# A hybrid decoder block on eight cores: first loads, row norm, gate, softmax and projections rearranged

### What does this kernel compute?

```python
h = rms_norm(x, g_mix); proj = h @ w_in          # 1024 -> 3584 = rq rk rv rg sq sk sv, 512 each
rq, rk = rotary(rq), rotary(rk) * 128**-0.5      # 4 retention heads of 128
ro = rms_norm(chunkwise_retention(rq, rk, rv))   # chunks of 128, a state carried between chunks
ro = ro * silu(rg)                               # the gate
sq, sk = rms_norm(sq), rms_norm(sk)              # 8 stick-breaking heads of 64
z = (sq @ sk.T) / 8                              # strictly causal
w = exp(log_sigmoid(z) + reverse_cumsum(log_sigmoid(-z)))    # the sum excludes its own column
x = x + concat(ro, w @ sv) @ w_out
xq = rms_norm(rms_norm(x, g_xattn) @ w_xq)       # 4 heads of 256, against 256 memory tokens
x = x + softmax(xq @ xk.T / 16) @ xv @ w_xo
x = x + square(relu(rms_norm(x, g_mlp) @ w_up)) @ w_down     # 1024 -> 4096 -> 1024
```

### Which lines change?

1. **First loads.** Positions, frequencies and the first two blocks of x are issued ahead of the other eleven constants. The end of the rotary table (job `rt`) comes after tile 0's fronts, and its rows for tiles 0 and 1 are copied on VectorE, not through DRAM. The stores to scratch (`ws`) become jobs of SP's list; the pieces of `w_in` are asked for as sk rk rv sv rq rg sq.
2. **Row norm.** The front becomes `fs` (square with sum, VectorE), `fr` (logarithm and exponential, ScalarE) and `fh` (scaling, VectorE); likewise `ofs`, `ofr`, `ofh` and `hfs`, `hfr`, `hfh` in the cross parts. GpSimd has no part in it. `front_chain` ties the fronts of the next tile to the `sv` jobs.
3. **Gate and softmax.** VectorE copies `rg` out of PSUM, ScalarE works on the copy (`rgs`), VectorE multiplies later. The softmax scores are copied out too (two buffers), the exponential runs in place, the products go to four half buffers, and `pt` is cut in halves of 4 transposes. `xq`, `xs`, `pt` and `xa` alternate.
4. **Retention.** An own tile's list is rk, rq, rv, and then rg, sk, sq, sv alternating with the retention jobs.
5. **Weights.** The ring's slots are shifted, WO is loaded behind the last `sq` of tile 7, WQ and WX behind its last `sv`, each with its own semaphore. The memory's keys and values still follow the drain.
6. **MLP.** TensorE does the up matmuls of the next slice ahead of the down matmuls of this one.

```diff
-EVEN_PIECES = ['sk', 'rk', 'rv', 'sv']
-OWN_PIECES = ['sk', 'sq', 'rg', 'rk', 'rq', 'rv', 'sv']
+EVEN_PIECES = ['rk', 'rv', 'sk', 'sv']
+OWN_PIECES = ['rk', 'rq', 'rv', 'rg', 'sk', 'sq', 'sv']
...
+def slot_of(q):
+    return (q + 2) % 3
...
+def front_chain(m, at, nxt):
+    put = []
+    i0, i1, i2, i3 = at
+    put += [(i0 - 2, ('fs', nxt, 0)), (i0 - 1, ('fr', nxt, 0)), (i0, ('fh', nxt, 0)), (i1, ('ft', nxt, 0))]
+    put += [(i0 - 1, ('fs', nxt, 1)), (i0, ('fr', nxt, 1)), (i1, ('fh', nxt, 1)), (i2, ('ft', nxt, 1))]
+    if nxt != MEMT:
+        put += [(i1, ('fs', nxt, 2)), (i2, ('fr', nxt, 2)), (i3, ('fh', nxt, 2)), (i3 + 1, ('ft', nxt, 2))]
+        put += [(i2, ('fs', nxt, 3)), (i3, ('fr', nxt, 3)), (i3 + 1, ('fh', nxt, 3)), (i3 + 2, ('ft', nxt, 3))]
+    for i, key in put:
+        a = min(i, len(m) - 1)
+        m[a][1].append((i - a, key))
...
+        ret = []
         for h in range(4):
-            for k in range(3):
-                m.append((('sc', T, h, k), []))
+            ret += [(('sc', T, h, k), []) for k in range(3)]
             if h:
-                m.append((('ro', T, h - 1), [(3, ('ron', T, h - 1)), (5, ('rom', T, h - 1))]))
-        m.append((('kv', T), []))
-        m.append((('ro', T, 3), [(2, ('ron', T, 3)), (4, ('rom', T, 3))]))
+                ret.append((('ro', T, h - 1), [(3, ('ron', T, h - 1)), (5, ('rom', T, h - 1))]))
+        ret.append((('kv', T), []))
+        ret.append((('ro', T, 3), [(3, ('ron', T, 3)), (5, ('rom', T, 3))]))
+        m = proj['rk'] + proj['rq'] + proj['rv']
+        late = proj['rg'] + proj['sk'] + proj['sq'] + proj['sv']
+        for i, x in enumerate(late):
+            m.append(x)
+            m.append(ret[i])
+        m.append(ret[16])
+    elif T == 0:
+        m = proj['sk'] + proj['rk'] + proj['rv'] + proj['sv'] + [(('kv', T), [])]
     else:
-        m.append((('kv', T), []))
+        m = proj['rk'] + proj['rv'] + proj['sk'][:2] + [(('kv', T), [])] + proj['sk'][2:] + proj['sv']
+    if nxt is not None:
+        front_chain(m, [i for i, (k, _) in enumerate(m) if k[0] == 'sv'], nxt)
...
+        d = ((0, 1, 2, 3), (0, 1, 2, 3), (0, 1, 1, 2), (0, 0, 0, 0))[b]
+        m.append((('wo', o, b, 1), [(x, (k, o, b)) for x, k in zip(d, ('ofs', 'ofr', 'ofh', 'oft'))]))
+    xq = [(('xq', o, d), [(1 if d == 3 else 2, ('xst', o, d // 2))] if d % 2 else []) for d in range(8)]
+    xs = [[(('xs', o, b, hp), [(1, ('xe', o, b, hp)), (2, ('xn', o, b, hp))]) for b in range(4)] for hp in range(2)]
+    pt = [[(('pt', o, b, hp), []) for b in range(4)] for hp in range(2)]
...
+    m += xq[:4]
     for b in range(4):
-        for hp in range(2):
-            m.append((('xs', o, b, hp), [(0, ('xe', o, b, hp)), (0 if b == 3 and hp else 1, ('xn', o, b, hp))]
-                      + ([((3, 3, 2, 0)[b], ('pt', o, b))] if hp else [])))
-    for d in range(8):
-        m.append((('xa', o, d), []))
+        m += [xq[4 + b], xs[0][b]]
+    for b in range(4):
+        m += [pt[0][b], xs[1][b]]
+    for b in range(4):
+        m += [xa[b], pt[1][b]]
+    m += xa[4:]
...
+    ('open', None, [('fs', 0, 0), ('fs', 0, 1), ('fr', 0, 0), ('fr', 0, 1), ('fh', 0, 0), ('fh', 0, 1), ('ft', 0, 0), ('ft', 0, 1),
+                                ('fs', 0, 2), ('fs', 0, 3), ('fr', 0, 2), ('fr', 0, 3), ('fh', 0, 2), ('fh', 0, 3), ('ft', 0, 2), ('ft', 0, 3),
+                                ('rt', 0)]
...
+            if k == ('sv', 0, 0):
+                res += [('ws', p) for p in ('sk', 'rk', 'rv', 'sv', 'rq', 'rg', 'sq')]
...
+            if k == LAST_RING:
+                res.append(('ow', 0))
+            if k == ('sv', 7, 3):
+                res.append(('ow', 1))
...
+        sp.dma_start(out=posi, in_=posd).then_inc(sm['const_ld'], 16)
+        sp.dma_start(out=invf, in_=invfd).then_inc(sm['const_ld'], 16)
+        for b in range(2):
+            sp.dma_start(out=XT[b][:], in_=x_rows(0, b)).then_inc(sm['x_ld%d' % b], 16)
...
-                pool.dma_start(out=WO, in_=w_out_v).then_inc(sm['ow_ld'], 16)
-                pool.dma_start(out=WQ, in_=w_xq_v).then_inc(sm['ow_ld'], 16)
...
-                pool.dma_start(out=WX, in_=w_xo_v).then_inc(sm['ow_ld'], 16)
...
+        elif kind == 'ow' and key[1] == 0:
+            full(pool, LAST_RING)
+            pool.dma_start(out=WO, in_=w_out_v).then_inc(sm['wo_ld'], 16)
+        elif kind == 'ow' and key[1] == 1:
+            full(pool, ('sv', 7, 3))
+            pool.wait_ge(sm['rot_done'], len(ROT))
+            pool.dma_start(out=WQ, in_=w_xq_v).then_inc(sm['wq_ld'], 16)
+            pool.dma_start(out=WX, in_=w_xo_v).then_inc(sm['wx_ld'], 16)
...
+        mlp_pe_up(pe, 0)
         for c in range(8):
-            wb = c % 2
-            pe.wait_ge(sm['wu_ld%d' % wb], 32 * (c // 2 + 1))
...
+            if c < 7:
+                mlp_pe_up(pe, c + 1)
+            mlp_pe_down(pe, c)
...
-            act.activation(out=dst, in_=src, func=AF.Square, accum_out=st[:, s0:s0 + 1]).then_inc(ss, 1)
...
+            x = SG[(T // 2) % 2][:, key[2], :]
+            k = me.inc(act.activation(out=SIGB, in_=x, func=AF.Exp, scale=-1.0))
...
+                ins = act.activation(out=PBf[n % 2][:, h, :], in_=PBf[n % 2][:, h, :], func=AF.Exp, scale=st[:, c:c + 1],
+                                     bias=st[:, s0 + 2 + h:s0 + 3 + h], accum_out=st[:, s0 + 4 + h:s0 + 5 + h])
+            ins.then_inc(sm['x_p'], 1)
...
+            if kind == 'fs':
+                dve.wait_ge(sm['x_ld%d' % (f % 2)], 16 * (f // 2 + 1))
+                if f >= 2:
+                    full(dve, FT_BY[f - 2])
+                dve.scalar_tensor_tensor(out=HB[f % 2], in0=XT[f % 2], scalar=1.0, in1=XT[f % 2], op0=ALU.mult, op1=ALU.mult,
+                                         accum_out=st[:, s0:s0 + 1]).then_inc(sm['f_ss'], 1)
+            else:
+                dve.wait_ge(sm['f_rs'], f + 1)
+                dve.tensor_scalar(out=HB[f % 2], in0=XT[f % 2], scalar1=st[:, s0 + 2:s0 + 3], scalar2=None,
+                                  op0=ALU.mult).then_inc(sm['f_hb'], 1)
...
+            dve.tensor_copy(out=SG[o % 2][:, h, :], in_=bank(b)).then_inc(free, 1)
...
+            dve.tensor_tensor(out=SG[o % 2][:, h, :], in0=SG[o % 2][:, h, :], in1=SIGB, op=ALU.mult).then_inc(sm['sg_done'], 1)
...
+            if n >= 2:
+                dve.wait_ge(sm['x_pb'], n - 1)
+            dve.tensor_copy(out=PBf[n % 2], in_=bank(b).rearrange("p (h m) -> p h m", h=2))
+            dve.tensor_reduce(out=st[:, s0:s0 + 2], in_=bank(b).rearrange("p (h m) -> p h m", h=2), axis=AX.X,
+                              op=ALU.max).then_inc(free, 1)
```

More of the change, by code:

```diff
@@ new lines, in pe_program, with mlp_pe_up @@
+            mlp_pe_down(pe, c)
+    def mlp_pe_up(pe, c):
+        wb = c % 2
+        pe.wait_ge(sm['wu_ld%d' % wb], 32 * (c // 2 + 1))
+        for n in range(16):
+            g = 16 * c + n
+            j, t4 = n // 4, n % 4
+            if g >= 4:
+                pe.wait_ge(sm['f_rel'], g - 3)
+            for kc in range(8):
+                ins = pe.matmul(bank(g % 4), WUc[wb][:, kc, j * 128:(j + 1) * 128], hmT[:, t4, kc, :],
+                                start=kc == 0, stop=kc == 7)
+            ins.then_inc(sm['f_up'], 1)
```

348 lines of the change are left out of this document (161 added, 187 removed).

### What does the profiler show before the change?

How to read it: one execution, slowest core, us unless ns; L and a number is a source line. 1 busy time by engine, 2 the same in 40 slices (tenths; PEclk the granted TensorE clock), 3 DMA queues, 4 the chain that set the end, 5 groups by cost and what they waited for, 6 DMA issues and landing times.

```text
span 2291.5 us, 30157 instructions; the slowest of 8 cores (2271.5 to 2291.5 us)
## 1 busy us (share of the span) xinstructions
PE 1758.6 (77%) x9032; PEld 672.0 (29%) x9032; DVE 910.0 (40%) x1452; ACT 1291.9 (56%) x1828; POOL 475.8 (21%) x399
## 2 busy tenths in 40 slices
...
GB/s 166 233 42 51 28 109 53 106 38 97 56 54 62 129 37 56 37 38 1 160 25 1 28 65 19 1 85 8 1 71 132 58 166 38 38 37 38 38 15 147
DMA packets 53737, 146.95 MB, mean 64 GB/s; under 512 B 5200, under 2 KB 26704, under 8 KB 46928
## 3 DMA queue, kind: packets, MB, share of 16 engines
...
## 4 chain that ended last, share of the span: by engine, by line
PE 59%; ACT 12%; issue 9%; DVE 8%; DMA 4%; POOL 4%; another core or an unknown queue 1%; SPq 1%; DVEq 0%; ACTq 0%; POOLq 0%
PE ps L771 10%; PE ps L782 10%; PE ps L831 6%; PE ps L1058 5%; PE ps L821 5%; PE ps L1036 4%; PE ps L1069 3%; PE ps L948 3%; PE ps L1051 2%; ACT s_PR L1160 2%; ACT s_AM L1236 2%; DMA s_PR<-w_xo 2%; PE ps L1080 2%; PE ps L1002 2%; PE ps L937 2%
## 5 line engine op out<-in xcount | busy, mean ns | idle before, releaser
L1547 DVE CAST s_AM<-ps 128x512 bf16<-128x512 f32 (+3 forms) x304 | 197.1, 648 | 472.3 <-PE ps L1069 470.9
L1230 ACT ACTIVATE s_AM<-s_AM 128x1024 bf16<-128x1024 f32 (+2 forms) x320 | 315.3, 985 | 0.4
L1225 ACT ACTIVATE s_AM<-ps 128x1024 f32<-128x1024 f32 (+3 forms) x256 | 241.1, 942 | 112.5 <-PE ps L1036 55.5
L1236 ACT ACTIVATE s_AM<-ps 128x1024 bf16<-128x1024 f32 (+3 forms) x256 | 240.7, 940 | 104.9 <-PE ps L1058 98.8
L1300 DVE TENSOR_TENSOR s_PR<-ps,s_PR 128x512 f32<-128x512 f32 x256 | 176.3, 691 | 285.6 <-PE ps L782 257.8
L782 PE MATMUL ps<-s_AM,s_KV 128*128 128x512 bf16 x1024 | 222.3, 379 | 14.5 <-ACT s_KV L1138 14.5
L1136 ACT ACTIVATE s_PR<-ps 128x512 f32<-128x512 f32 x128 | 76.4, 597 | 269.3 <-PE ps L771 269.0
L771 PE MATMUL ps<-s_KV,s_AM 128*128 128x512 bf16 x1024 | 225.0, 382 | 1.7 <-DVEq L1290 1.7
L1058 PE MATMUL ps<-s_AM,s_negU 128*128 128x512 bf16 (+3 forms) x640 | 200.5, 398 | 0.5 <-ACT s_AM L1230 0.3
L831 PE MATMUL ps<-s_PR 128*128 128x512 bf16 x672 | 185.9, 390 | 14.8 <-DVE s_PR L1402 8.5
L727 POOL TENSOR_SCALAR s_PR<-s_PR,s_st 128x1024 bf16<-128x1024 f32 x32 | 91.0, 2844 | 471.2 <-ACT s_st L1164 471.2
...
## 6 DMA issues: line engine op xcount, KB each, us to landing
...
```

What stands on the lines that cost most here:

```text
L1225: act.activation(out=Ebuf[t % 2][:, :, cs], in_=zwide(t, cs), func=AF.Exp, **kw).then_inc(sm['a_E'], 1)
L1230: act.activation(out=Lb[t % 2][:, :, cs], in_=Ebuf[t % 2][:, :, cs], func=AF.Ln, bias=1.0).then_inc(sm['a_L'], 1)
L1236: act.activation(out=wT[t % 2][:, :, cs], in_=zwide(t, cs), func=AF.Exp, **kw).then_inc(sm['a_w'], 1)
L1547: dve.tensor_copy(out=CSb[t % 2][:, cs], in_=bank(5)[:, cs]).then_inc(sm['a_cs'], 1)
```

### What were the times without the change?

| | |
|---|---|
| median of 3 runs | 2281.89 us (2281.68 to 2468.29) |
| profiled execution | 2293.35 us |
| its span, core 4 (the other cores: 2271.5 to 2281.8) | 2291.5 us |
| busy in the span: TensorE / VectorE / ScalarE / GpSimd | 1758.6 / 910.0 / 1291.9 / 475.8 us |
| chain that ended last: TensorE / ScalarE / issue / VectorE / DMA / GpSimd | 59 / 12 / 9 / 8 / 4 / 4% |

### What was expected?

It took the opening as bound by loads, sweep 0 by TensorE, sweeps 1 to 3 by ScalarE and the MLP by TensorE. Gains of 320 us from 2293 left 1973, times 0.995 1963 us; range 1880 to 2090.

### What happened to the run time?

Change in run time: -9.8%.

The changed kernel takes 2067.89 us (median of four runs) against 2290.71 for the kernel before; the ratio is 0.9016, with an interval of 0.8889 to 0.9143. Timed again in five rounds it is 0.8989, 0.8975 to 0.9003, with a median of 2054.45.

The account below looks back on a forecast made before the run.

Parts of the forecast that it names:

- the likeliest case: Whole kernel: faster, with the forecast of 1963 us holding; chance 0.70.
- The opening: Up to sweep 0: x and positions loaded first start sweep 0 at about 200, not 254.65; gain 55 us, 35 to 80.
- The prices on VectorE: Row norm: square with sum 1.2 us and scaling 0.8 us a block; 66 blocks add 132 us to VectorE.
- Sweep 0: First sweep, TensorE's: at clock 0.85 and 88% busy it takes 190 us; gain 32, 15 to 55.
- Sweeps 1 and 2, and sweep 3: ScalarE limits them, with less work at 85, 87.5 and 91% busy; gains 23, 27 and, with the stop, 147 us.
- The stop: After sweep 2: 48.6 us falls to some 12 as weights load inside sweep 2; within a gain of 147.
- The last cross part and the MLP: Kernel's end: half of 43 us idle goes, gain 22; TensorE's waits for squared up-values go, gain 14.
- VectorE's order: Sweeps: norms and copies queued on VectorE delay the steps by 117 us, giving 2080; chance 0.12.
- Lock-step: Sweeps: VectorE and ScalarE wait on each other at 82 handovers, 413 us, giving 2376, slower than before; chance 0.03.
- Lower clock: Sweeps: TensorE's granted clock falls to 0.81 throughout, 120 us more, giving 2083; chance 0.06.

Follow-up runs that it names:

- the experiment: The changed kernel with the MLP's order undone (up, down, up, down): 2077.64 us, ratio 0.9096; the MLP takes 470.1 us.

### Why the prediction came out as it did

The time lies in the range of 1880 to 2090 and the likeliest case, faster with no rival in force at its price, is the one that came. But the forecast of 1963 was 105 us too low (91 against the second timing): the sum had 320 us where the profiled executions give 238. Step by step:

- **The opening: right in its mechanism.** Tile 1's projections began at 112.7, where 112 was forecast from a block of x behind 26 us of stores. The first projection came at 54.8, not 64. That 112 was met so closely is luck in part: the first projection came 9 us sooner than forecast, and VectorE read the last rk of tile 0 at 76.8 all the same, where 77 was forecast, as that tile took longer. Sweep 0 began at 207.9, not 200: tile 1 took 95.2, not 88. What was not seen is that VectorE, given the norm, becomes the opening's limit (the version with 12 squares moved back gained 13.4).
- **The prices on VectorE: near.** Forecast 1.2 and 0.8 us a block, 132 us in all; measured 1.37 and 1.22 for the squares, 0.08 more to read each sum, and 0.80 and 0.75, 142 us in all; the groups by shape (the squares of fronts and cross parts, then the scalings; count, busy us, mean ns) are

```profile
L1359 DVE SCALAR_TENSOR_TENSOR s_PR<-s_PR 128x1024 bf16<-128x1024 f32 x34 | 46.6, 1372 | 35.1 <-DMA s_PR<-xv 35.1
L1373 DVE SCALAR_TENSOR_TENSOR s_PR<-s_PR 128x1024 bf16<-128x1024 f32 x32 | 39.0, 1219 | 0.8 <-DVE s_st L1586 0.5 <-DVE s_PR L1528 0.2
L1363 DVE TENSOR_SCALAR s_PR<-s_PR,s_st 128x1024 bf16<-128x1024 f32 x34 | 27.0, 801 | 0.9 <-ACT s_st L1196 0.8
L1377 DVE TENSOR_SCALAR s_PR<-s_PR,s_st 128x1024 bf16<-128x1024 f32 x32 | 24.0, 749 | 3.6 <-ACT s_st L1196 3.3 <-issue 0.3
```

- **Sweep 0: right in size (28 of 32), by luck.** The forecast had 10 us of it from a clock of 0.85, chosen between the rows' 0.81 and 0.99, and 22 from a TensorE 88% busy. But TensorE is 81% busy, as before (80%), and its waits fell only from 48 to 41 us: 21 us came from the clock, as the same 870 matmuls took 157 us instead of 178 at a granted clock of 0.95 instead of 0.80. Why the clock was higher no run shows.
- **Sweeps 1 and 2, and sweep 3: the step that failed.** The sum made ScalarE their limit, took its work off and divided by a busy share read from its best 20 us. ScalarE with 108 us less work gave back 9, so it is not their limit. The time is better accounted for on TensorE, where more work did make the sweeps longer. (That its busy time and its waits add up to the length of every sweep of both kernels, within 4 us, names no limit by itself: VectorE's do so too, within 5 in the changed kernel.) For the sweeps before, all four:

```profile
sum 1463.90, PE 1132.65 PEld 383.52 DVE 589.75 ACT 1059.86 POOL 326.56; mean PE 283.16 PEld 95.88 DVE 147.44 ACT 264.97 POOL 81.64
```

  TensorE's 1132.7 busy and 342 of waits, less small overlaps, make up 1463.9; after, 1085.5 and 226 make up 1303.6. So 160 us went: 47 of TensorE's busy time, at a higher granted clock, and 116 of waits, 36 of these at the stop (48.0 to 12.4). In sweep 1 the waits were 44 us and are 45, and the gain is nothing where 23 were forecast: the 2.8 on GpSimd's norm are gone, the 6.0 on the gate have become 2.2 on the copy of `rg`, and others stand in their place.

```profile
PE ps L1077 <- ACT s_AM L1267: 8.6, 11, 2.6
PE ps L1077 <- DVE s_AM L1427: 6.9, 2, 3.5
PE ps L877 <- POOL s_PR L709: 4.3, 1, 4.3
PE ps L859 <- DVE s_PR L1510: 3.8, 3, 2.0
```

  These are the largest four of 15 groups, 38 waits in all; what a better order could do for them was not tried, and retention alternating with the projections was not tried alone either. In sweep 2 the forecast 27 came as 22, on TensorE's list again: 11 less of busy time and 15 less of waits, less small overlaps. In sweep 3, 91% for ScalarE would have put TensorE at 92 to 93% of 458 us; ScalarE came to 80% and TensorE to 85%. TensorE's waits, with the stop's rest as the longest of the first:

```profile
PE ps L1092 <- DVE s_AM L1615: 20.9, 11, 12.4
PE ps L847 <- DVE s_PR L1377: 15.8, 5, 4.3
PE ps L1032 <- DVE s_PR L1575: 9.0, 9, 2.0
PE ps L1011 <- DVE s_st L1549: 6.1, 6, 1.2
```

  The softmax and the scaling, 73 us of waits in the earlier trace rows, have become some 31 on the norm's scaling, the values' drains and the scores' maximum, all on VectorE. The 32.2 us of the earlier trace rows on ScalarE's third pass are 3.3 there, and 21.9 with the squares back on ScalarE, so in sweep 3 work taken off ScalarE did pay, as a wait of TensorE and not by ScalarE's busy share.
- **The stop: mis-sized.** 12 us were forecast for it in sweep 3's stage; the drain of GpSimd, which no term had, held it 16.5 us longer: that is what came back with the loads moved behind it. The weights' loads were costed at nothing because they had been moved; what had to be asked is which instruction behind them on the same engine waits for them.
- **The last cross part and the MLP.** 14 of 22 and 17 of 14: that half of the idle time goes was a guess, while the MLP's term was a count of waits, which the experiment gave back.
- **The rivals.** VectorE's order came, at a sixth of its price: TensorE's waits on the column sums' copy went from 2.7 to 23 us outside the stop, where 117 would have been the whole, and with the squares on ScalarE they are 3. Giving VectorE 51 us of scaling back gained nothing that shows. Lock-step would have made the kernel slower. Lower clock: in the profiled execution the opposite came. By the Trainium skill, page "TensorE: Matmul & The Clock Gate", section "Seeing it yourself", a die with three cores in dense matmuls drops to 13/16; the trace of this execution does not agree, since in the MLP all eight cores have a granted clock of 1.00, the upper level, over 434 us at 99% busy and more. The first and the last core (columns of the earlier trace rows):

```profile
1606.10:2040.00 433.90, 431.79 (x1972) 196.71 (x2011) 171.91 (x249) 155.81 (x255) 17.52 (x24) 1.00 0.29 63
1606.10:2040.00 433.90, 431.72 (x2001) 195.52 (x1998) 176.83 (x256) 151.06 (x246) 17.52 (x24) 1.00 0.26 62
```
